# A hybrid encoder layer on eight cores: earlier loads, a re-ordered first stage, two key buffers and moved copies

## The chip, the cores and the metric

The kernel runs on all 8 cores of one Trainium2 chip. A core has TensorE (PE, with its weight loads PEld), VectorE (DVE), ScalarE (ACT), GpSimd (POOL) and SyncE (SP), which here issues transfers; POOL and ACT issue some too. Each engine runs its own instructions in order and waits on semaphores. Cores 0, 2, 4 and 6 run one program, called the head here, cores 1, 3, 5 and 7 another, called the tail. The time is that of the slowest core, in microseconds (us); lower is better.

## The reference

For each of 4 sequences of 4096 tokens and 1024 channels, cut to what matters:

```python
h = rmsnorm(x, norm_mix_pre)
q_m, k_m, v_m, i_m, f_m, o_m, q_f, k_f, v_f, f_f, g_a, g_b = split(h @ w_in)
h_a = mlstm_chunkwise(q_m, k_m, v_m, softcap(i), log_sigmoid(softcap(f)))   # 4 heads, carried state
h_a = rmsnorm_per_head(h_a) * sigmoid(o_m)
h_b = forgetting_attention(q_f, k_f, v_f, log_sigmoid(f_f))                 # 8 heads, causal
merged = sigmoid(g_a + b_a) * (h_a @ w_branch_a) + sigmoid(g_b + b_b) * (h_b @ w_branch_b)
x = x + rmsnorm(merged @ w_out)
u = causal_dwconv(rmsnorm(x) @ w_up)                                        # width 3
a, g = split(u)
x = x + rmsnorm((gelu(g) * a) @ w_down)
```

## The kernel before

Two cores share one sequence, cut into 32 blocks of 128 tokens. The head owns blocks 0 to 18 and needs nothing else. The tail owns the last 13 (and keeps one more for the convolution), but must run keys, values and the carried state over the 18 blocks before as well. Each program goes through five stages, engine by engine in the same order: the memory stage (`mem_pe`, `mem_act`, `mem_dve`, `mem_pool`, `mem_sp`), the attention stage (`fox_*`), the merge of the branches (`merge_*`), the output projection (`out_*`) and the gated MLP, here called the mixer (`ffn_*`). There is no planner at run time: the order of the work is the order in which the Python emits it, and every wait is written out.

In the memory stage a block of x is loaded by SP (`load_x`, L1318), squared on ACT (L678), its mean square goes to DVE (L912), the reciprocal root to POOL (L1244), DVE scales it (`scale`, L931), PE transposes it (L426) and DVE copies the transpose out (`xT_out`, L942). The memory weights come as 12 pieces of 1 MB (`load_w`, L1326; pieces 0, 1 hold the key weights, 2, 3 the query's, 4 to 7 the value's, 8 to 11 the output gate's). A piece is cast to bf16 on ACT (L688) or DVE (`cast`, L920), and its buffer (4 in the head) is loaded again when the cast is done. `first_sp` issues the first loads before SP branches into the head's or the tail's program; `mem_sp` issues the others behind the branch.

Queries and keys are projected for a tile of up to 4 chunks at once (`QK_proj`, L491: 4 heads each, 8 products of 512 columns for each head) and copied by ACT (`QK_out`, L719) into one buffer `qkT`. Values and output gates are projected chunk by chunk in two halves of 8 products (`V_proj`, `O_proj`, both through `project`, L461) and copied by ACT (L707, L727). A step of the loop over `STEPS` takes chunk c through `numerator(c)` (L528 to L540), then prepares chunk c+1: `scores` (L502), `k_trans` (L514), `V_proj`, `update` of the state with chunk c (L561), transposes of later blocks, `O_proj`. DVE answers with `mask_scores` (L947), `k_out` (L952), `num_norm` (from L959), `update` (L1003) and `ha_out` (L983). A step is called fresh when chunk c+1 is the first of a tile. Gate logits of a group of blocks are summed by two products (`gate_sums`, L573) that need a logarithm from ACT, passed on by DVE (`gate_log`, L1038).

At the end of the memory stage SP stores the last block of the branch's output, then transposes all of it from memory (`fox_sp`, L1649, five transfers in the head). Behind them in SP's queue stand the transposes of the attention's finished tiles (L1661). Each tile has one of two buffers `hbk`, so that DVE's `tile_end` of tile 2 waits until tile 0 has been transposed, and DVE's copies of projected keys and values (L1555), for which PE waits, stand behind it.

In the attention stage PE runs logits (L1444) three positions ahead of the weighted values (L1468); positions of one head go over query tiles (5 in the head program) and key blocks j. On the diagonal POOL masks the weights (L1642), and PE waits for it. POOL also issues, in the same order, the loads of the weights of attention head h+2 (`load_qkv`, L1310, three transfers) as soon as the last projection of head h has run, and 22 copies that cast the mixer's weights to bf16 in device memory, spread evenly over the positions (L1634 for `w_down`, 1 MB read; L1636 for `w_up`, 2 MB read).

In the mixer PE projects up with three pairs of PSUM banks in turn (L2009) and projects the blocks of the tile down (L2030), in two pairs in turn (`oset`): the pair that the next tile's first up-projection will use, and the pair 6, 7. An up-projection of a new tile waits for the block of the tile before that last used its pair.

## Time and profile before

| | us |
|---|---|
| median of 3 runs | 1611.7 (1606.87 to 1632.8) |
| the profiled execution's own time | 1611.01 |
| its span (core 2, a head, the slowest) | 1609.5 |
| spans of the head cores 0, 2, 4, 6 | 1604.0, 1609.5, 1607.2, 1604.3 |
| spans of the tail cores 1, 3, 5, 7 | 1599.4, 1597.8, 1599.6, 1599.7 |
| PE busy on core 2 | 1515.2 (94%) |
| memory, attention, merge, output, mixer stage on core 2, to about | 325, 725, 980, 1046, 1609.5 |

The span runs from the first to the last instruction of a core; the profiled execution takes 1.5 us more than the span of its slowest core. PE's busy time includes slow products: a product of 512 columns takes about 0.22 us at the full clock and 0.43 at half of it. What PE waits for is read from the views of waits, and where it waits from the timelines.

### The profile page before, as it was taken

Reading aid. Unit: us, or ns where it says so; the run is one execution under the profiler, and the core shown is the slowest. Engines: PE = TensorE matmul, PEld = TensorE weight load, DVE = VectorE, ACT = ScalarE, POOL = GpSimd, SP = SyncE. Lnnn points to the kernel's source line nnn. Section 1 sums busy time; section 2 is a strip of 40 time slices with the busy share of each in tenths; the row PEclk is TensorE's granted clock in tenths of the full one; section 3 lists DMA queues with packets and bytes.
Section 4 is the critical chain, followed back from the end, with each engine's and each line's share of the span. In section 5 each row is a group of like instructions: output and inputs, shape, how many; then the busy total and the mean of one; then the engine's idle time right before and its main releaser. Section 6 shows DMA issues by size and latency. Waiting matters only on the chain.

```text
span 1609.5 us, 29921 instructions; the slowest of 8 cores (1597.8 to 1609.5 us)
## 1 busy us (share of the span) xinstructions
PE 1515.2 (94%) x9876; PEld 817.1 (51%) x9876; DVE 774.4 (48%) x1471; ACT 817.2 (51%) x1650; POOL 476.1 (30%) x600
## 2 busy tenths in 40 slices
PE   3778899998999999999999999999999999999997
PEld 2344454565666766764444444444444444444463
DVE  3365455522333333333222224788388387387492
ACT  3456566565777777772111123666165165264261
POOL 1011012012223122222223234843344343344342
PEclk9989999999999999999999999999999999999999
DMA  7621102285564544553112235576254354354351
GB/s 244 221 84 54 34 21 40 41 139 91 72 100 65 77 73 72 115 70 108 53 53 83 75 53 164 177 266 193 66 165 138 83 164 132 104 145 118 121 175 42
DMA packets 125487, 172.59 MB, mean 107 GB/s; under 512 B 89488, under 2 KB 91792, under 8 KB 121744
## 3 DMA queue, kind: packets, MB, share of 16 engines
q1 hardware_dynamic: 94976, 144.80, 30.8%
q0 software_dynamic: 30208, 25.69, 10.8%
q8 instruction: 85, 1.39, 0.4%
q14 instruction: 74, 0.61, 0.2%
q10 hardware_dynamic: 144, 0.10, 0.0%
HBM read 166.38 MB, written 32.24 MB: 123 GB/s over the span
## 4 chain that ended last, share of the span: by engine, by line
PE 82%; DVE 4%; ACT 4%; issue 4%; SPq 2%; POOL 2%; DMA 1%; DVEq 0%; ACTq 0%; POOLq 0%
PE psum L2009 19%; PE psum L1708 16%; PE psum L2030 10%; PE psum L1430 7%; PE psum L461 6%; PE psum L1468 5%; PE psum L1444 5%; PE psum L1813 4%; PE psum L1424 4%; PE psum L491 4%; SPq L1649 2%; DVE arena L2113 1%; DMA arena<-w_mem 1%; ACT arena L749 1%; ACT arena L2052 1%
## 5 line engine op out<-in xcount | busy, mean ns | idle before, releaser
L2009 PE MATMUL psum<-arena 128*128 128x512 bf16 (+1 forms) x1760 | 362.9, 368 | 8.1 <-DVE arena L2113 7.4
L1547 ACT ACTIVATE arena<-psum,arena 128x512 bf16<-128x512 f32 (+3 forms) x472 | 282.7, 604 | 106.5 <-PE psum L1444 89.5
L2113 DVE SCALAR_TENSOR_TENSOR arena<-psum,arena 128x511 f32<-128x511 f32 (+3 forms) x440 | 306.1, 720 | 55.4 <-POOL arena L2160 26.0
L2009 PEld LDWEIGHTS psum<-arena 128*128 128x128 bf16 x1760 | 171.8, 98 | 198.4 <-issue 10.7
L1708 PE MATMUL psum<-arena 128*128 128x486 bf16 (+1 forms) x1240 | 255.1, 368 | 0.0
L1708 PEld LDWEIGHTS psum<-arena 128*128 128x128 bf16 x1240 | 120.4, 97 | 134.4
L2030 PE MATMUL psum<-arena 128*128 128x512 bf16 x836 | 181.7, 379 | 2.5 <-POOL arena L2167 2.5
L1430 PE MATMUL psum<-arena 128*128 128x512 bf16 (+1 forms) x640 | 179.9, 371 | 4.2 <-DVE arena L1555 4.2
L1468 PE MATMUL psum<-arena 128*128 128x129 bf16 x1520 | 163.9, 221 | 9.6 <-POOL arena L1642 9.6
L2167 POOL TENSOR_TENSOR arena<-arena 128x512 bf16<-128x512 f32 (+1 forms) x110 | 134.5, 1223 | 129.4 <-ACT arena L2064 129.4
L1555 DVE CAST arena<-psum 128x512 bf16<-128x512 f32 (+1 forms) x116 | 76.8, 662 | 192.2 <-PE psum L1430 152.0
L2052 ACT ACTIVATE arena<-psum,arena 128x512 f32<-128x512 f32 (+1 forms) x220 | 159.1, 758 | 8.9 <-PE psum L2009 8.9
L1444 PE MATMUL psum<-arena 128*128 128x512 bf16 (+3 forms) x472 | 159.7, 339 | 2.6 <-issue 1.5
L1468 PEld LDWEIGHTS psum<-arena 128*128 128x128 bf16 x1520 | 118.1, 98 | 77.8 <-issue 14.3
L1727 ACT ACTIVATE arena<-psum,arena 128x486 f32<-128x486 f32 (+1 forms) x77 | 51.2, 666 | 197.7 <-PE psum L1708 164.2
L1642 POOL TENSOR_TENSOR arena<-arena 128x128 bf16<-128x128 bf16 x152 | 64.1, 427 | 293.8 <-ACT arena L1547 291.2
L461 PE MATMUL psum<-arena 128*128 128x512 bf16 x608 | 142.2, 388 | 2.8 <-ACT arena L727 2.3
L1742 DVE TENSOR_TENSOR arena<-psum,arena 128x486 f32<-128x486 f32 (+1 forms) x80 | 53.0, 665 | 186.6 <-ACT arena L1727 181.1
L2030 PEld LDWEIGHTS psum<-arena 128*128 128x128 bf16 x836 | 81.6, 98 | 101.7 <-issue 4.3
L1769 POOL TENSOR_TENSOR arena<-arena 128x486 bf16<-128x486 f32 (+1 forms) x40 | 50.7, 1268 | 182.2 <-DVE arena L1742 150.1
L2064 ACT ACTIVATE arena<-arena 128x512 f32<-128x512 f32 (+1 forms) x110 | 67.1, 610 | 54.1 <-DVE arena L2113 54.1
L461 PEld LDWEIGHTS psum<-arena 128*128 128x128 bf16 x608 | 59.0, 100 | 69.5 <-issue 9.0
(145 smaller groups left out, 1580.8 us busy)
## 6 DMA issues: line engine op xcount, KB each, us to landing
arena<-wup_scr SPq DMA_DIRECT2D x110, 512.0 KB, 4.0
arena<-w_merge SPq DMA_DIRECT2D x32, 512.0 KB, 5.0
arena<-w_mem SPq DMA_DIRECT2D x12, 1024.0 KB, 7.2
wup_scr<-w_up POOLq DMA_DIRECT2D x11, 1024.0 KB, 9.7
arena<-x SPq DMA_DIRECT2D x20, 512.0 KB, 4.6
arena<-x SPq DMA_DIRECT2D x9, 1024.0 KB, 7.3
out<-arena SPq DMA_DIRECT2D x18, 512.0 KB, 3.0
arena<-w_fox POOLq DMA_DIRECT2D x24, 256.0 KB, 6.0
```

The source lines that it names most:

```text
L461: ins = e.matmul(bank(bk), lhsT=xv[:, kc, :], rhs=Wm.ap[:, kc, col:col + 512], start=(kc == 0), stop=(kc == KC - 1))
L1430: ins = e.matmul(bank(bk)[:, 0:w], lhsT=w3[:, kc, :], rhs=tv[:, kc, :], start=(kc == 0), stop=(kc == KC - 1))
L1444: e.matmul(bank(lgb)[:, 0:a.hi - a.c0], lhsT=kT[s_].ap[:, a.j * P:(a.j + 1) * P], rhs=qT[s_].ap[:, eb0 * P + a.c0:eb0 * P + a.hi], start=T ...
L1468: ins = e.matmul(bank(acc[i // 2])[:, (i % 2) * 129:(i % 2) * 129 + 129], lhsT=pt.ap[:, i * P:(i + 1) * P], rhs=vx[s_].ap[:, a.j, :], star ...
L1547: e.activation(out=pT[n % 6].ap[:, a.c0:a.hi], in_=bank(LG[n % 2])[:, 0:a.hi - a.c0], func=AF.Exp, scale=QSCALE, bias=bias_c.ap[:, n % NSH ...
L1555: e.tensor_copy(out=o_, in_=i_).then_inc(*prj_dve.inc(pc.m))
L1708: ins = e.matmul(bank(k % 2 * 4 + i)[:, 0:w], lhsT=Wd[cc % 2].ap[:, i, kc, :], rhs=src.ap[:, kc, t0:t0 + w], start=(kc == 0), stop=(kc == ...
L2009: ins = e.matmul(bank(bs[ag])[:, lo:hi], lhsT=Wup[g % NW].ap[:, kc, ag, :], rhs=xn2T.ap[:, kc, lo:hi], start=(kc == 0), stop=(kc == KC - 1))
L2030: ins = e.matmul(bank(bs[hh]), lhsT=actb.ap[:, fc, bl * P:(bl + 1) * P], rhs=Wdn(fc)[:, hh * 512:(hh + 1) * 512], start=(fc == 0), stop=(f ...
L2052: ins = e.activation(out=yb.ap[:, ag, b0:hi], in_=bank(bs[ag])[:, b0:hi], func=AF.Identity, scale=cw_pp[:, 2, ci:ci + 1], bias=cb_pp[:, ci ...
L2113: ins = e.scalar_tensor_tensor(out=yb.ap[:, ag, c0:hi], in0=bank(bs[ag])[:, c0 - sh:hi - sh], scalar=cw_pp[:, jw, ci:ci + 1], in1=yb.ap[:, ...
L2167: e.tensor_tensor(out=actb.ap[:, f, b0:hi], in0=glb[g % 2].ap[:, b0:hi], in1=yb.ap[:, 0, b0:hi], op=ALU.mult).then_inc(*act_pool.inc(g))
```

## The change

- SP: x block 4 and weight piece 1 are issued before the branch. The tail keeps block 4 in a buffer of its own, and its weight buffers are taken in another order.
- Head, before the loop: DVE computes mean squares ahead of the scalings that wait for them, copies transposes out one position later, and spreads the weight casts between the gate operations; ACT squares five blocks before its first cast. PE projects all key heads before the gate sums. Of the values and output gates only chunks 0 to 2 and chunk 0 are projected here; the values of chunk 3 and the gates of chunk 1 go into the loop's steps 2 and 0.
- Tail, before the loop: the second block is squared before the first cast; the cast of piece 1 comes behind the scaling of block 1; the key projection of block 0 comes behind the transpose of block 1.
- Loop: the keys of the next tile are projected at the end of the step before the fresh one, into a second buffer (`qkTs`); the queries stay in the fresh step. In fresh steps the gate sums come behind both output gate halves.
- Attention, POOL: the weights of head h+2 are loaded at key block 4 of the last query tile, and the mixer's copies go at key block 1 of the last three query tiles of each head.
- Mixer: the last block of every tile now uses banks 6, 7, so in tiles of three blocks the two pairs change places.

```diff
-            self.SLOT = [0, 1, 2, 3, 4, 0, 1, 2, 3, 0, 1, 2]
+            self.SLOT = [0, 1, 3, 4, 0, 1, 2, 3, 0, 1, 2, 3]
...
+    qkTs = [qkT0, Buf((wst[3] if head else xin[0]).lo, [2, 4, 512], BF16)]
+    def qkT(c):
+        return qkTs[hf.TILE_OF[c] % 2].ap
+    def next_tile(c):
+        return c + 2 < NB and own(c + 2) and lcol(c + 2) == 0
...  (mem_pe, head, before the loop)
-            QK_proj(0, (1,), (0, 1, 2))
+            QK_proj(0, (1,))
+            k_trans(0)
             gate_sums(0, SB1)
-            QK_proj(0, (1,), (3,))
-            k_trans(0)
             QK_proj(0, (0,))
             scores(0)
+            for c in range(2):
+                for hv in range(2):
+                    V_proj(c, hv)
+            O_proj(0, 0)
             for hv in range(2):
-                for c in range(4):
-                    V_proj(c, hv)
-            for ho in range(2):
-                for c in range(2):
-                    O_proj(c, ho)
+                V_proj(2, hv)
+            O_proj(0, 1)
...  (mem_pe, loop)
-            v_done, o_done = head and c < 3, head and c < 1
+            v_done = head and c < 2
...
-                    QK_proj(cn)
+                    QK_proj(cn, (0,))
...
             if s.own_n:
-                if not o_done:
-                    O_proj(cn, 0)
-                if s.late is not None:
+                O_proj(cn, 0)
+                if s.late is not None and not s.fresh:
                     gate_sums(s.late, TB)
-                if not o_done:
-                    O_proj(cn, 1)
+                O_proj(cn, 1)
+                if s.late is not None and s.fresh:
+                    gate_sums(s.late, TB)
             for b in s.tails[1:]:
                 xpose(b, SB1)
+            if next_tile(c):
+                QK_proj(c + 2, (1,))
...  (mem_act, loop, at the end of a step)
+            if next_tile(c):
+                QK_out(c + 2, (1,))
...  (mem_dve, head, before the loop)
             square_of(2)
+            square_of(3)
+            mean_squares()
             scale(2)
-            square_of(3)
+            square_of(4)
+            mean_squares()
+            scale(3)
             xT_out(2, TB)
-            scale(3)
-            square_of(4)
+            scale(4)
             xT_out(3, RB[0])
-            scale(4)
             xT_out(4, TB)
...  (first_sp)
         load_x(e, 3)
+        load_x(e, 4)
+        load_w(e, 1)
...  (fox_pool)
-            for pc in SCHED[n]:
-                if pc.last and (pc.m + 1) % NM == 0 and pc.h < 6:
-                    e.wait_ge(*prj_pe.at(pc.m))
-                    load_qkv(e, pc.h + 2)
-            g = n // PER
-            if g < NG and n % PER == PER // 3:
-                e.dma_start(out=wdn_scr[:, 2 * g:2 * g + 2, :], ...)
-            if g < NG and n % PER == PER - 2:
-                e.dma_start(out=wup_scr[:, g, :], in_=wu_d[g, :, :])...
+            if a.ti == NT - 1 and a.j == 4 and a.h < 6:
+                e.wait_ge(*prj_pe.at(NM * (a.h + 1) - 1))
+                load_qkv(e, a.h + 2)
+            if a.ti >= NT - 3 and a.j == 1 and jobs < 2 * NG:
+                g = jobs // 2
+                (w_up copy g if jobs is odd, else w_down copy g)
+                jobs += 1
...  (mixer banks)
+    def apart(ti, ib):
+        return (len(blocks_of(ti)) - 1 - ib) % 2 == 0
     def oset(ti, ib):
-        return ((6, 7), uset(NFC * (ti + 1)))[(ib + 1) % 2]
+        return (6, 7) if apart(ti, ib) else uset(NFC * (ti + 1))
...
-                if ti and f < 3 and bs == oset(ti - 1, 0):
-                    need(e, dtm_dve.at(last_with(ti - 1, 0)))
+                if ti and f == 0:
+                    need(e, dtm_dve.at(last_with(ti - 1, False)))
```

On DVE of the head, from the scaling of block 2 (first SCALAR_TENSOR_TENSOR shown) to the first cast of a weight piece on DVE (CAST 128x4x512); TENSOR_SCALAR is a mean square, COPY a transpose copied out. Before:

```order
L931 SCALAR_TENSOR_TENSOR arena<-arena 128x1024
L942 COPY arena<-psum 128x8x128
L912 TENSOR_SCALAR arena<-arena 128x1
L931 SCALAR_TENSOR_TENSOR arena<-arena 128x1024
L942 COPY arena<-psum 128x8x128
L912 TENSOR_SCALAR arena<-arena 128x1
L931 SCALAR_TENSOR_TENSOR arena<-arena 128x1024
L942 COPY arena<-psum 128x8x128
L920 CAST arena<-arena 128x4x512
```

And now:

```order
L946 SCALAR_TENSOR_TENSOR arena<-arena 128x1024
L927 TENSOR_SCALAR arena<-arena 128x1
L946 SCALAR_TENSOR_TENSOR arena<-arena 128x1024
L957 COPY arena<-psum 128x8x128
L946 SCALAR_TENSOR_TENSOR arena<-arena 128x1024
L957 COPY arena<-psum 128x8x128 x2
L935 CAST arena<-arena 128x4x512
```

The mean squares stand ahead of the copies, and each scaling no longer stands behind the copy of the block before it.

On POOL of the head, the first positions of the attention stage (TENSOR_TENSOR 128x128 is the masking of one diagonal block, four to a full tile). Before:

```order
L1634 DMA wdn_scr<-w_down 128x2048
L1642 TENSOR_TENSOR arena<-arena 128x128 x5
L1310 DMA arena<-w_fox 128x8x128 x3
L1642 TENSOR_TENSOR arena<-arena 128x128 x3
L1636 DMA wup_scr<-w_up 128x4096
L1634 DMA wdn_scr<-w_down 128x2048
L1642 TENSOR_TENSOR arena<-arena 128x128 x14
```

And now:

```order
L1649 DMA wdn_scr<-w_down 128x2048
L1656 TENSOR_TENSOR arena<-arena 128x128 x4
L1647 DMA wup_scr<-w_up 128x4096
L1656 TENSOR_TENSOR arena<-arena 128x128 x4
L1649 DMA wdn_scr<-w_down 128x2048
L1323 DMA arena<-w_fox 128x8x128 x3
L1656 TENSOR_TENSOR arena<-arena 128x128 x11
```

The three loads of `w_fox` leave the middle of a tile's masks, and the first copy of `w_up` moves ahead of the fourth tile's masks, right behind the third tile's.

On PE of the head, from the first key projection to the end of the projections before the loop (L491 and L501 are keys and queries, L573 and L583 the gate sums, L514 and L524 `k_trans`, L502 and L512 scores, L461 and L471 values and output gates). Before:

```order
L491 MATMUL psum<-arena 128x512 x24
L573 MATMUL psum<-arena 128x60
L574 MATMUL psum<-arena 128x60
L491 MATMUL psum<-arena 128x512 x8
L514 MATMUL psum<-arena 128x128 x4
L491 MATMUL psum<-arena 128x512 x32
L502 MATMUL psum<-arena 128x128 x4
L461 MATMUL psum<-arena 128x512 x96
```

And now:

```order
L501 MATMUL psum<-arena 128x512 x32
L524 MATMUL psum<-arena 128x128 x4
L583 MATMUL psum<-arena 128x60
L584 MATMUL psum<-arena 128x60
L501 MATMUL psum<-arena 128x512 x32
L512 MATMUL psum<-arena 128x128 x4
L471 MATMUL psum<-arena 128x512 x64
```

The gate sums have moved behind all keys and `k_trans`, and 32 of the 96 products of values and output gates have left this place for steps 0 and 2.

## Rows read from the trace of the kernel before

**Rows 1.** The spans and mean granted clocks of the cores.

```profile
core 2: 1609.5 us, clock 0.987
core 7: 1599.7 us, clock 0.993
```

**Rows 2.** Busy by stretch, core 2: stretch, length, PE, PEld, DVE, ACT, POOL, clock, DMA.

```profile
0.00:30.00 30.00, 6.53 (x81) 5.63 (x82) 12.18 (x19) 9.03 (x13) 4.93 (x17) 1.00 0.85 277
30.00:82.00 52.00, 42.35 (x212) 19.62 (x210) 19.92 (x34) 23.47 (x56) 1.62 (x3) 0.95 0.60 206
82.00:135.00 53.00, 39.95 (x296) 22.46 (x296) 30.11 (x84) 29.38 (x72) 6.23 (x9) 0.88 0.18 56
```

**Rows 3.** Timeline of core 2, DVE: start, duration, engine, line, [idle before <- releaser].

```profile
17.77 1.28 DVE L931 SCALAR_TENSOR_TENSOR arena<-arena 128x1024 bf16<-128x1024 f32 x1 [0.86 <-POOL arena L1244]
20.32 0.69 DVE L942 COPY arena<-psum 128x1024 bf16<-128x1024 bf16 x1 [1.27 <-PE psum L426]
21.93 1.28 DVE L931 SCALAR_TENSOR_TENSOR arena<-arena 128x1024 bf16<-128x1024 f32 x1 [0.86 <-POOL arena L1244]
29.26 1.22 DVE L920 CAST arena<-arena 128x2048 bf16<-128x2048 f32 x1
```

**Rows 4.** Timeline of core 2, SP's queue in the first 60 us.

```profile
3.41 11.64 SPq L1318 DMA_DIRECT2D arena<-x  x3
15.11 28.65 SPq L1326 DMA_DIRECT2D arena<-w_mem  x8
```

**Rows 5.** Timeline of core 2, PE, from the scores of chunk 0.

```profile
49.19 0.38 PE L502 MATMUL psum<-arena 128*128 128x128 bf16 x4 [0.95 <-ACT arena L786]
49.41 17.43 PE L461 MATMUL psum<-arena 128*128 128x512 bf16 x80
69.10 1.02 PE L461 MATMUL psum<-arena 128*128 128x512 bf16 x4 [2.27 <-ACT arena L727]
70.63 4.33 PE L461 MATMUL psum<-arena 128*128 128x512 bf16 x12 [0.51 <-DVE arena L920]
```

**Rows 6.** PE's waits, core 2, 60 to 365 us: total, times, longest.

```profile
PE psum L561 <- DVE arena L959: 9.3, 5, 3.8
PE psum L573 <- DVE arena L1038: 5.8, 2, 2.9
PE psum L439 <- DVE arena L1026: 1.3, 1, 1.3
```

**Rows 7.** PE's waits, core 2, 365 to 725 us.

```profile
PE psum L1468 <- POOL arena L1642: 9.6, 7, 1.8
PE psum L1430 <- DVE arena L1555: 4.2, 1, 4.2
```

**Rows 8.** PE's wait of the same kind on core 4, another head.

```profile
PE psum L1430 <- DVE arena L1555: 1.7, 1, 1.7
```

**Rows 9.** Timeline of core 2, POOL in the attention stage.

```profile
352.76 0.42 POOL L1642 TENSOR_TENSOR arena<-arena 128x128 bf16<-128x128 bf16 x1 [0.20 <-ACT arena L1547]
373.98 2.69 POOL L1310 DMA_DIRECT2D arena<-w_fox  x3 [1.21 <-PE psum L1424]
```

**Rows 10.** The chain of waits, core 2, around 347 to 365 us: start, duration, what.

```profile
346.91 10.47 SPq L1649
357.42 4.88 SPq L1649
362.40 2.44 DMA arena<-arena
```

**Rows 11.** The w_down copies (L1634), core 2: issue to landing.

```profile
DMA to landing us min/median/max: 5.0/6.8/13.3
```

**Rows 12.** The w_up copies (L1636), core 2: issue to landing.

```profile
DMA to landing us min/median/max: 7.9/9.7/11.2
```

**Rows 13.** PE's waits on core 1, a tail, in its first 135 us and the mixer.

```profile
PE psum L461 <- DVE arena L920: 5.7, 1, 5.7
PE psum L2009 <- DVE arena L2147: 7.5, 2, 3.8
```

More of the change, by code:

```diff
@@ L791, in mem_act @@
         if head:
-            square(0)
-            square(1)
+            for b in range(5):
+                square(b)
             cast(0)
-            for b in range(2, 5):
-                square(b)
             gate_tanh(0)
@@ L882, in mem_act @@
             if s.own_n:
-                if not o_done:
-                    O_out(cn, 0)
-                if s.late is not None:
+                O_out(cn, 0)
+                if s.late is not None and not s.fresh:
                     gate_weights(s.late)
@@ L888, in mem_act @@
                 square(s.tails[0] + 2)
-            if s.own_n and not o_done:
+            if s.own_n:
                 O_out(cn, 1)
+                if s.late is not None and s.fresh:
+                    gate_weights(s.late)
             for b in s.tails[1:]:
@@ L1357, in mem_sp @@
         else:
[L1358 to L1359 removed]
+            for b in range(5, 8):
                 load_x(e, b)
```

123 lines of the change are left out of this document (60 added, 63 removed).

## The prediction

> **What bounds the kernel now.** I read the view of cores first: the slowest core is a head, and the tails end 9.8 us earlier, core 7 latest of them [rows 1]. A change to the heads alone can therefore win 9.8 us before the tails set the end; both programs have to be summed. The view by stretch comes next: a core of 1609.5 us with PE busy for 1515.2 (94%) can win only where PE waits. The reader is to see the memory stage: PE is busy for 6.5 of the first 30 us, 42.4 of the next 52 and 40.0 of the next 53, and the granted clock there is 0.95 and 0.88, so that some products run at half the clock, 1.2 GHz [rows 2]. The timelines show what PE waits for before the loop [rows 3 to 5], the views of waits what it waits for in the loop and in the attention stage [rows 6, 7]. The chain of waits shows one more place, SP's queue of transposes between the two stages [rows 10]. In the mixer the heads have tiles of four blocks, whose banks stay as they were, and a last tile of three with no tile behind it: nothing there for them.
>
> The sum is made against the profiled execution: 1611.0 us, 1.5 above its span, and 0.7 under the median of the runs, 1611.7.
>
> **The heads, part by part.**
>
> *A. Up to the first scores.* From one scaling to the next DVE takes 21.93 − 17.77 = 4.16 us, of which 1.28 are the scaling and 0.69 the copy; the rest is the way through PE (1.27 idle) and through POOL (0.86) [rows 3]. From the scaling of block 2 to the first cast go 29.26 − 17.77 = 11.5 us, for 3 × 1.28 + 3 × 0.69 = 5.9 us of work. In the new order the mean squares and roots stand ahead, and only two PE waits can remain: 5.9 + 2 × 1.3 = 8.5, 3.0 less. The constants' copy and one mean square leave the way to the first two scalings, which I estimate at 1.5 more. Then all keys run in one piece, without the wait of the gate sums between them; another 1. Sum −5.5, with −7 as the end if every wait goes and 0 as the other: block 4 and piece 1 are already on the way, yet the second piece of the queries cannot be cast before SP has issued it (a rival below).
>
> *B. From the scores to the loop.* Here PE takes 17.43 us for 80 products, 0.218 each, so 1.74 for a half of 8. The twelve halves end at 70.63 + 4.33 = 74.96, which is 25.5 us after 49.41; at 0.218 they would take 20.9. The other 4.6 are the wait of 2.27 for a gate's copy on ACT, one of 0.51, and products at half clock [rows 5]. Now 8 halves: 13.9, plus 1.5 for the copy of the first gate half behind the state's scaling on ACT, 15.4. That is −10.1, of which 7.0 are only moved. Bounds: −11.6 and −7.0.
>
> *C. The four moved halves* come back in steps 0 and 2: at most 4 × 1.74 = +7.0. In these steps PE waits for DVE before the state's update, five waits of 9.3 us together, the longest 3.8 [rows 6]; a moved half fills such a wait only where it stands ahead of it, as one value half of chunk 3 does. The gate halves of chunk 1 come behind the update, in the rest of a step that DVE and ACT pace. I take half, +3.5; ends 0 and +7.0.
>
> *D. The gate sums in fresh steps.* PE waits twice for the logarithm, 5.8 us, the longest 2.9 [rows 6]. One half of an output gate (1.74) now runs first: −3.4. No gain if the logarithm is that much later, so 0 is the other end. Behind the sums nothing but the early logits waits; the weights they make are used a step later.
>
> *E. The keys a step sooner.* 32 products (7.0 us) move from each fresh step ahead of it, work for work. What can go is the wait before the fresh step's numerator, such as the 1.3 us of the gate logits [rows 6], at four tiles of which some don't wait: −2. What can come is a wait for the two projection banks, since ACT's copies now stand behind a square and a transpose of the old step; I bound it by 1 us a tile. Ends −4 and +4. The second buffer costs no time; in the head it is a weight buffer that is free by then.
>
> *F. POOL's loads.* PE waits 7 times for a mask, 9.6 us [rows 7]. Six of the waits are the three loads of one attention head: POOL spends 2.69 us on them, and waits for PE's projection 1.21 us before, with masks of the same tile behind them [rows 9]. At key block 4 of the last query tile there are 12 positions without a mask to come, and the projection has run seven positions before. −8.5; ends −9.6 and −4.
>
> *G. What is late next.* After the last block SP transposes the whole branch, and the attention's first tile stands behind that in SP's queue: it lands at 362.40 + 2.44 [rows 10]. PE waits 4.2 us for it on core 2 [rows 7], 1.7 on core 4 [rows 8]. One of these transposes took 10.47 us, its neighbour 4.88 [rows 10]: in that one the first w_down copy ran, with 13.3 us to landing against a median of 6.8 [rows 11]. So a copy of 1 MB cost a transpose 5.6 us. The change puts the first w_up copy, of 2 MB, right behind the masks of the third tile, which end at 353.2 [rows 9], before the last two transposes; until now it came after 374. Twice 5.6 would be +11.2. But only part of it lies before the transpose that PE needs, and core 4 waits less than half as long as core 2; +5, with ends 0 and +11.2. Where later copies fall, a transposed tile has at least twelve positions until it is needed: nothing.
>
> Sum of the heads: −5.5 − 10.1 + 3.5 − 3.4 − 2 − 8.5 + 5 = −21.0, so 1609.5 − 21.0 = 1588.5.
>
> **The tails.** Before the loop PE waits 5.7 us for the cast of weight piece 1 [rows 13], whose load was issued only behind SP's branch. Issued before it, the piece comes earlier, and block 1 no longer stands behind that cast on DVE. −9, from this wait and the later blocks that follow it; the ends are −3, if the other pieces come later by as much, and −12. In the mixer PE waits twice, 7.5 us, for the last block of a tile of three [rows 13]. With that block in banks 6, 7 the next tile starts at once, but its fourth up-projection then waits for the convolution, whose work queues behind the block's normalisation; half is left, −3.7. Sum 1599.7 − 12.7 = 1587. Heads and tails come out level, and the slowest of eight then tends up by a microsecond or so: 1588.5 + 1.5 + 1 = **1591 us**, 1.2% under before.
>
> **A rule against part A.** In the head SP's queue goes quiet after block 3: the entry that begins with it lasts until 15.05, and the next weight piece is issued at 15.11 [rows 4], although nothing in the program holds SP but the branch. The Trainium skill (Runtime: NRT & Kernel Launch, Instruction fetch mechanics) says why a branch can cost: a jump out of what is loaded forces a fetch by DMA before the engine goes on. No row here shows that fetch by itself. If SP's gap is a wait behind the loads that it has queued, the 1.5 MB more make it 5 to 6 us longer at the 277 GB/s of the first 30 us [rows 2], and the time is that of rival 2, 1596.5; if the gap is the branch alone, the sum stays 1591. The page names a fetch and no queue ahead of it, so by the page it would be 1591.
>
> **The rivals.**
> 1. *The transposes take the whole price.* G is +11.2 and PE runs slowly after the longer wait, 2 more. Heads 1596.7, time about 1598. For it: 10.47 against 4.88. Against it: the copy begins when more than half of the 10.47 us is over, and heads differ by 2.5 us in this wait [rows 7, 8]. Chance 0.17.
> 2. *SP comes back late.* The pieces of the queries and values wait for it, so A is 0 and the tails gain only 3 before the loop. Heads 1594, tails 1593; time 1596.5. For it: the gap of [rows 4]. Against it: the same bytes move in the same order, and four buffers are free. Chance 0.13.
> 3. *The steps take all that is moved, and the early keys wait for banks* (the change does not do what it says): C +7, E +4. Heads −11.5, time 1600. For it: the steps are paced by DVE. Chance 0.12.
> 4. *Slower.* The transposes of [rows 10] hardly move while POOL's copies run, and every copy of a head's first tiles does this to DVE's `tile_end`. To be slower than before the stall must be over 21 + 5 = 26 us, so more than two whole w_up copies of 9.7 us [rows 12] must stop them. Priced at three, 29 us in place of 5: time 1591 + 24 = 1615. Against it: under the first copy the transpose still moved, at about half speed. By the Trainium skill (DMA: Bandwidth & Descriptors, Queues, rings and completion order) the DMA engines take turns between queues, packet by packet, which speaks against it too. Chance 0.03.
> 5. *All ends meet low:* the heads lose 30, the tails 16; then the tails set the time, 1583.7 + 1.5, about 1585. Chance 0.08.
>
> **How the numbers follow.** My forecast has 0.47. The range holds cases 1 to 3 and 5 with their own spread: from 1579, under case 5, to 1605, above case 3. Two per cent, 32 us, is what a measurement of this kernel can tell from no change. Faster by that means under 1579.5: both programs would need it, the tails 20 us and more, and their two large waits here make 13.2 together. 0.04. Slower by 2% needs case 4 and half as much again: 0.02. Within 2%: 0.94.
>
> **What would show it.** A: the scores of chunk 0 at about 43.7 instead of 49.2. B and C: the first numerator near 59, the second step's end 10 us earlier than before. D: the two waits for the logarithm at 1.2 each. F: no wait of PE for a mask over 1 us. G: the last transposes of the branch lengthened, and PE's wait behind them near 9 instead of 4.2. Tails: no wait of PE for piece 1 over 2 us, and two waits at tile changes in the mixer halved. The forecast is wrong if the heads' first scores are not earlier, or if the wait of G is over 15 us.

## The result and the profile after

The changed kernel takes 1591.35 us, the median of 4 runs (1589.92 to 1594.45), where 1591 was forecast. Against the runs of the kernel before on the same chip the ratio is 0.9891, with a 95% interval of 0.9856 to 0.9927. That is 1.1% less time: the interval lies wholly below 1, but the gain is smaller than the 2% from which the prediction counts a kernel as faster.

In what follows a span "of the heads" or "of the tails" is the median over those cores in all runs of a kernel, cores and runs that were disturbed left out. Line numbers after the change are 10 to 18 higher than before it: L512 are the scores, L538 to L550 the numerator, L571 the state's update, L583 the gate sums, L1663 the transposes of the branch, L2027 the up-projection. In the runs further down they shift by a few lines more.

The view of cores of the profiled execution, a head and a tail; it answers [rows 1]:

```profile
core 5: 1588.5 us, clock 0.995
core 6: 1590.1 us, clock 0.993
```

Heads and tails now end together: 1585.7 and 1587.9 us, where they ended at 1604.7 and 1599.1 before (the runs of the kernel before beside x1). The heads won 19 us, the tails 11.

The timeline of PE on core 2, from the scores of chunk 0 to its first numerator (start, duration, engine, line, idle time before); it answers [rows 5]:

```profile
44.87 0.38 PE L512 MATMUL psum<-arena 128*128 128x128 bf16 x4 [0.95 <-ACT arena L798]
45.09 7.93 PE L471 MATMUL psum<-arena 128*128 128x512 bf16 x35
54.37 2.75 PE L471 MATMUL psum<-arena 128*128 128x512 bf16 x12 [1.35 <-DVE arena L935]
57.51 3.61 PE L471 MATMUL psum<-arena 128*128 128x512 bf16 x16 [0.39 <-ACT arena L739]
60.96 0.27 PE L538 MATMUL psum<-arena 128*128 128x256 bf16 x1
```

The scores come 4.3 us earlier than in [rows 5], and from them to the numerator go 16.1 us instead of 25.6. The wait of 1.35 for the cast of a weight piece is new.

The waits of PE on core 2, first from 60 to 365 us, then from 365 to 725 (total, times, longest); they answer [rows 6, 7]:

```profile
PE psum L571 <- DVE arena L974: 11.0, 5, 3.8
PE psum L1442 <- DVE arena L1567: 7.9, 1, 7.9
...
PE psum L501 <- ACT arena L739: 3.6, 2, 1.8
...
PE psum L583 <- DVE arena L1053: 2.4, 2, 1.2
PE psum L524 <- ACT arena L785: 2.1, 2, 1.1
...
PE psum L1480 <- POOL arena L1656: 0.2, 1, 0.2
```

The waits for the logarithm are 1.2 each, as forecast, and of the seven waits for masks one of 0.2 us is left. Three waits are new or longer: `k_trans` for the bank of the gate sums (L524), the early keys for their banks (L501), and the attention's first tile (L1442), 7.9 for 4.2. On cores 0, 4 and 6 that one is 6.0, 4.5 and 10.8.

Of the tail, on core 1, the first update of the state (timeline of PE) and the wait of PE for the convolution in the mixer; they answer [rows 13]:

```profile
49.42 0.27 PE L571 MATMUL psum<-arena 128*128 128x256 bf16 x1 [0.30 <-ACT arena L719]
...
PE psum L2027 <- DVE arena L2131: 4.7, 2, 3.0
```

Before, this update came at 57.94 and PE waited there for piece 1. The two waits of 3.8 for a block's normalisation are gone; in their place PE waits 3.0 and 1.7 for the convolution. The mixer's part of the span is 393.0 us in the mean of the four tails, where it was 398.3.

### The profile page after: what moved, and what is told of

The parts are those of the page before. It is cut to its first block, busy times and chain, and to the rows that moved or that the text cites. A ratio compares the mean times of both kernels' runs of the same rounds, so it can differ in the third digit from the quotient of the medians.

```text
span 1590.1 us, 29921 instructions; the slowest of 8 cores (1583.9 to 1590.1 us)
## 1 busy us (share of the span) xinstructions
PE 1505.4 (95%) x9876; PEld 813.3 (51%) x9876; DVE 773.6 (49%) x1471; ACT 817.6 (51%) x1650; POOL 478.5 (30%) x600
## 4 chain that ended last, share of the span: by engine, by line
PE 83%; DVE 4%; ACT 4%; issue 3%; DMA 2%; SPq 2%; POOL 1%; DVEq 0%; ACTq 0%; POOLq 0%
PE psum L2027 20%; PE psum L1722 16%; PE psum L2048 10%; PE psum L1442 7%; PE psum L471 5%; PE psum L1480 5%; PE psum L1456 5%; PE psum L501 4%; PE psum L1827 4%; PE psum L1436 4%; SPq L1663 2%; DVE arena L2131 1%; DMA arena<-x 1%; DMA arena<-arena 1%; ACT arena L2070 1%
## 5 line engine op out<-in xcount | busy, mean ns | idle before, releaser
L2027 PE MATMUL psum<-arena 128*128 128x512 bf16 (+1 forms) x1760 | 362.9, 368 | 9.9 <-DVE arena L2131 7.4
L2027 PEld LDWEIGHTS psum<-arena 128*128 128x128 bf16 x1760 | 171.8, 98 | 200.2 <-issue 12.4
L1442 PE MATMUL psum<-arena 128*128 128x512 bf16 (+1 forms) x640 | 179.9, 371 | 10.8 <-DVE arena L1567 10.8
L471 PE MATMUL psum<-arena 128*128 128x512 bf16 x608 | 139.1, 382 | 1.7 <-DVE arena L935 1.3
L1783 POOL TENSOR_TENSOR arena<-arena 128x486 bf16<-128x486 f32 (+1 forms) x40 | 50.7, 1269 | 182.2 <-DVE arena L1756 150.1
L471 PEld LDWEIGHTS psum<-arena 128*128 128x128 bf16 x608 | 58.1, 99 | 66.8 <-issue 4.8
```

The source lines that it names most:

```text
L471: ins = e.matmul(bank(bk), lhsT=xv[:, kc, :], rhs=Wm.ap[:, kc, col:col + 512], start=(kc == 0), stop=(kc == KC - 1))
L1442: ins = e.matmul(bank(bk)[:, 0:w], lhsT=w3[:, kc, :], rhs=tv[:, kc, :], start=(kc == 0), stop=(kc == KC - 1))
L2027: ins = e.matmul(bank(bs[ag])[:, lo:hi], lhsT=Wup[g % NW].ap[:, kc, ag, :], rhs=xn2T.ap[:, kc, lo:hi], start=(kc == 0), stop=(kc == KC - 1))
```

## The experiments

Most of them undo or move one thing in the changed kernel; x8, x9 and x12 look for a better one. A time is that of the slowest of both programs, so each verdict rests on the spans of the program that was edited.

| run | heads | tails | median time |
|---|---|---|---|
| changed kernel | 1585.7 | 1587.9 | 1591.4 (4 runs) |
| x1: first w_up copy later | 1578.3 | 1585.2 | 1589.4 (3) |
| x2: gate sums between | 1587.8 | 1587.6 | 1594.6 (3) |
| x3: keys in the fresh step | 1584.8 | 1586.8 | 1590.8 (2) |
| x4: POOL's schedule of before | 1589.4 | 1585.6 | 1593.2 (3) |
| x5: two loads behind the branch | 1585.9 | 1588.2 | 1591.4 (3) |
| x6: banks of before | 1585.2 | 1590.8 | 1595.5 (3) |
| x7: four halves ahead | 1595.2 | 1585.7 | 1600.2 (7) |
| x8: x1 and halo early | 1574.6 | 1582.5 | 1587.8 (3) |
| x9: x8, arms exchanged | 1575.8 | 1587.6 | 1591.5 (5) |
| x10: x7 and filled | 1591.7 | 1586.2 | 1594.8 (3) |
| x11: two w_up copies first | 1586.5 | 1586.6 | 1591.7 (6) |
| x12: x8 and addition later | 1576.8 | 1588.0 | 1594.3 (6) |

Runs x1 to x4 shared a chip, as did x5 to x8 and x9 to x11. Programs that an experiment left alone show how far a span moves by itself: the median of unchanged tails lay between 1585.2 and 1587.9.

**x1, the w_up copy.**

```diff
-            if a.ti >= NT - 3 and a.j == 1 and jobs < 2 * NG:
+            if a.ti >= NT - 3 and a.j == 1 and jobs < 2 * NG and not (head and n < NSH and a.ti == NT - 2):
```

> The changed kernel, but in the heads the first w_up copy (2 MB) does not go at the fourth tile of attention head 0; it goes one position later in the list, at the fifth tile, about where the kernel before had it. The w_down copy at the third tile stays. Theory (G): this copy stretches the last transposes that stand ahead of the attention's first transposed tile, so PE's wait for DVE's copy there (7.9 us on core 2, 10.8 on core 6) falls to 1 to 5 us, as before the change, and the heads end 4 to 8 us earlier (about 1580); the tails stay near 1587 and set the time, 1588 to 1590. Rival (the transposes are late for another reason, SP's queue or the branch's own end): the wait stays at 8 to 11 us and the heads do not move by more than 1 us.

Windows of 340 to 372 us on core 6 (stretch, length, busy time of PE, PEld, DVE, ACT, POOL, then clock and DMA), the changed kernel first, then x1:

```profile
340.00:372.00 32.00, 21.22 (x212) 14.91 (x210) 5.88 (x16) 14.40 (x25) 4.89 (x8) 0.84 0.79 95
...
340.00:372.00 32.00, 30.72 (x319) 21.95 (x321) 9.89 (x27) 23.51 (x40) 7.89 (x15) 1.00 0.69 94
```

PE's wait for the first transposed tile is 1.1, 2.0, 3.1 and 1.0 us on the four heads, in place of 6.0, 7.9, 4.5 and 10.8. The heads end 7.4 us earlier, 5.5 by the wait; the rest I put down to the clock, which on core 6 falls to 0.84 where PE is idle for 10.8 us and stays at 1.00 here. The theory holds, but what the copy stretches differs from head to head. The last transpose of the branch in SP's queue, and behind it the landing of the tile's own transpose (chain of waits), on cores 0 and 6 of the changed kernel, then on core 6 of x1:

```profile
339.59 8.58 SPq L1663
348.28 2.46 DMA arena<-arena
...
337.16 7.06 SPq L1663
344.32 10.03 DMA arena<-arena
...
336.25 3.96 SPq L1663
340.31 3.29 DMA arena<-arena
```

On cores 0 and 2 the branch's last transpose is longer (8.6 us for 4.0), on core 4 the tile's own (7.7 for 3.3), on core 6 both. The time moves by 2.0 us only, since the tails set it.

**x11, the same question from the other side.** In the heads the copies 0 and 1 of `w_up` stand first, ahead of those of `w_down`:

```diff
+                if head and jobs < 4:
+                    g, up = jobs % 2, jobs < 2
```

> The changed kernel, but in the heads the first four copies stand in the order w_up 0, w_up 1, w_down 0, w_down 1: both copies that run beside the branch's last transposes now read 2 MB, 1 MB more in all. Theory (G, by the amount copied): the wait of PE for the first transposed tile, 7.3 us in the mean of the four heads now and 1.8 without the 2 MB copy (run x1), grows by half of that difference, to about 10; the heads end 2 to 4 us later, about 1589, and the time is 1592 to 1595. Rival 4 of the prediction (the transposes hardly move while such copies run): the wait grows to 15 us and more, heads 1594 and later. A third (only the copy right beside the last two transposes counts): the wait stays near 7.

The wait on core 0:

```profile
PE psum L1442 <- DVE arena L1567: 8.0, 1, 8.0
```

The other heads waited 8.1, 6.8 and 8.1: 7.8 in the mean for 7.3. One MB more made the wait 0.5 us longer, not 2 to 4, as the third reading has it. Its reason is not shown, though. The transpose beside the added MB, the fourth of five, does take longer (9.1 us in the mean of the heads for 7.0), and so does the last (8.7 for 7.1); but the tile's own transpose lands after 2.5 us on all four heads, where it took 2.5, 2.5, 7.7 and 10.0, and the two nearly cancel. In two of the six runs two heads each ended 12 to 16 us later than their median; the profiled execution, which is another run, shows nothing of it. A trace of x7 (below) shows a head that ended as late.

**x2, the gate sums.**

```diff
-                if s.late is not None and not s.fresh:
+                if s.late is not None:
                     gate_sums(s.late, TB)
                 O_proj(cn, 1)
-                if s.late is not None and s.fresh:
-                    gate_sums(s.late, TB)
```

and the same in ACT's order.

> The changed kernel with one part undone: in fresh steps the gate sums stand between the two output gate halves again. Prediction's term D: the two waits of PE for the logarithm go back from 1.2 to 2.9 us each, so the heads end 3.4 us later. Theory from the two traces: the saved wait had only moved (DVE waits 8.9 instead of 5.9 us for the gate copy, and then PE for DVE's numerators and for the transpose bank), so the heads end 0 to 2 us earlier, and DVE's wait for the gate copy is back near 6 us. Time within 2 us of the changed kernel either way.

Windows of the fresh step and the one behind it on core 6, the changed kernel first, then x2:

```profile
103.30:122.80 19.50, 17.38 (x125) 9.22 (x122) 8.00 (x23) 10.95 (x24) 1.56 (x2) 1.00 0.04 4
122.80:138.40 15.60, 10.67 (x100) 6.31 (x97) 8.72 (x28) 11.32 (x33) 2.11 (x3) 1.00 0.29 98
...
105.50:128.80 23.30, 19.34 (x121) 10.01 (x120) 8.76 (x28) 13.33 (x31) 2.11 (x3) 0.89 0.10 34
128.80:141.50 12.70, 11.14 (x101) 6.84 (x100) 8.15 (x23) 9.34 (x25) 1.56 (x2) 0.94 0.19 64
```

DVE's wait for ACT's copy of the gate sums on core 0, the changed kernel, then x2:

```profile
DVE arena L1060 <- ACT arena L785: 8.9, 3, 3.4
...
DVE arena L1056 <- ACT arena L783: 5.9, 3, 2.1
```

The theory from the traces missed, though DVE's wait is back at 5.9 as it said, and the 3.4 of the prediction is nearer. In the changed kernel the fresh step is shorter by 3.8 us and the next one longer by 2.9, because DVE waits longer for the gate copy (3.0 us more in three waits on core 0) and `k_trans` for its bank (2.1 in two). But with the longer waits back the granted clock falls to 0.89 and 0.94, and the products of those steps run partly at 1.2 GHz. From the first numerator to that of chunk 12 the heads need 182.7 us in the mean of four, against 180.4: the move is worth 2.3, some 1.1 where the clock holds (core 0) and 3.6 where it does not (core 6).

**x3, the keys.** `QK_proj(cn, (0,))` is `QK_proj(cn)` again and the early calls are gone, on PE and on ACT.

> The changed kernel with one part undone: keys and queries of a tile are projected together in the fresh step again (the second buffer stays, unused ahead of time). Prediction's term E: heads 2 us later (ends: 4 earlier to 4 later). Theory from the two traces: the early keys bring nothing in the heads, since ACT's copies of them stand between output gates and keys (PE waits 3.6 us for the projection banks, new) and the step behind is paced by DVE; the heads end within 1 us of the changed kernel, and those 3.6 us are gone. The tails have the same loop: within 1 us too.

The 3.6 us of L501 are gone (0.4 is left), and the same twelve chunks take 179.4 us in the mean (178.2 to 181.0 on single heads), 1.0 less than with the early keys. The theory holds: the second buffer and the early step bring the heads nothing. Whether they cost that 1.0 is not settled, since the heads of x3 differ by more.

**x4, POOL.** `fox_pool` is that of the kernel before.

> The changed kernel with one part undone: POOL issues the loads of the attention weights as soon as the last projection of a head has run, and the mixer's copies spread evenly, as the kernel before did. Terms F and G together: PE's seven waits for masks come back, 9.6 us, and the wait for the first transposed tile falls from 8 to 11 us to 1 to 5; heads 9.4 - 5 = about 4 us later, 1590 to 1592. Rival (the mask waits are covered by other waits, F is nothing): heads 4 to 6 us earlier. Tails by either: within 2 us.

The waits of PE for masks on core 0, from 365 to 725 us:

```profile
PE psum L1481 <- POOL arena L1655: 8.1, 6, 1.8
```

With one of 1.5 ahead of that stretch it is 9.6 again, and the wait for the first tile is 1.2 us there and 0.5 on core 2. The heads end 3.7 us later than in the changed kernel, as expected, and 11.1 later than in x1, which keeps all of the new schedule but one copy. So the new schedule wins 11 and the one copy takes back 7.4. x4 also puts the mixer's other copies back, so the 11 is not the loads' alone; 9.4 of it are the waits for masks.

**x5, the two loads.** `load_x(e, 4)` and `load_w(e, 1)` go back behind the branch.

> The changed kernel with one part undone: x block 4 and weight piece 1 are issued behind SP's branch again. Tails: theory from the traces (the cast of piece 1 paced the first projections): the state's first update comes 6 to 9 us later and the tails end as much later, 1593 to 1597, and set the time, about 1596. Rival (the re-ordered casts and scalings alone made the tails' prologue shorter): tails within 2 us of the changed kernel. Heads: SP's queue should show its gap after block 3 again, the next issue near 15 us instead of without a gap; the first scores of chunk 0 then 0 to 2 us later, since piece 1 is cast only at about 30 us anyway. Rival of the prediction (term A rests on these loads): scores 4 us later, back at 48 to 49.

Timelines of core 1: the cast of piece 1 on DVE (idle time and its cause in brackets) in the changed kernel, then in x5, and PE's first update in x5:

```profile
22.14 1.23 DVE L935 CAST arena<-arena 128x2048 bf16<-128x2048 f32 x1 [1.20 <-DMA arena<-w_mem]
...
23.88 1.23 DVE L935 CAST arena<-arena 128x2048 bf16<-128x2048 f32 x1 [4.94 <-DMA arena<-w_mem]
...
51.41 0.27 PE L571 MATMUL psum<-arena 128*128 128x256 bf16 x1 [0.29 <-ACT arena L719]
```

The theory missed. The update comes at 51.6 us in the mean of the four tails, against 49.8 in the changed kernel and 57.7 before (the traces of x1 to x4, x6 and x7, which leave this part of the tails alone, have 48.7 to 49.7): the loads are worth 2 to 3 us, and the 6 that x5 keeps against the kernel before are left for the orders on ACT, DVE, POOL and PE, which no run undoes. The rival comes nearer: by their spans the tails lose 0.3 us against the changed kernel and 2.5 against x7 on the same chip. The heads' scores of chunk 0 come at 45.1 for 45.0, so there the loads are worth nothing. SP's first issue behind the branch on cores 0, 2, 4 and 6 is at 11.4, 14.2, 14.2 and 14.1 us in x5, and at 16.8, 13.1, 16.4 and 10.1 with both loads ahead of it.

**x6, the mixer's banks.** `oset` and its waits are those of the kernel before.

> The changed kernel with the mixer's banks as before: in tiles of three blocks the last block shares its pair with the next tile's first up-projection. Prediction: tails 3.7 us later; by the two traces 4.9 later (two waits of 3.8 for the normalisation come back, and the waits of 3.0 and 1.7 for the convolution at the same places go or shrink). Rival: the waits for the convolution stay behind the others, and tails end 7.5 us later. Heads: nothing (within 1 us).

PE's waits on core 1 in the mixer:

```profile
PE psum L2023 <- DVE arena L2161: 7.5, 2, 3.8
...
PE psum L2023 <- DVE arena L2127: 3.0, 1, 3.0
```

The tails end 5.1 us later than those of x7, which are unchanged and ran beside them, but only 2.9 later than the changed kernel's; the mixer's part of the span takes 399.6 us in the mean of the four tails for 393.0. The heads stay. So the banks are worth 3 to 7 us: the theory's 4.9 lies within and so does the prediction's 3.7, and the rival's 7.5 just outside.

**x7, the four halves ahead of the loop again.** They stand behind the other eight, and steps 0 and 2 leave them out.

```diff
             O_proj(0, 1)
+            for hv in range(2):
+                V_proj(3, hv)
+            for hv in range(2):
+                O_proj(1, hv)
```

> The changed kernel, but in the heads the values of chunk 3 and the output gates of chunk 1 are projected before the loop again, behind the other eight halves (order of the eight as changed). Terms B and C: the first numerator comes 7 us later (near 68), and of that steps 0 and 2 give back 3.5 by the prediction, so the heads end 3.5 us later. Theory from the traces: step 0 is 2 us shorter and step 2 1.5 to 3.5 us shorter, so the heads end 2 to 4 us later. Rival (the loop's steps are paced by DVE, so moving work between them is free of cost or gain for PE): steps do not shorten, heads 7 us later.

Windows of the first three steps on core 2 (from numerator to numerator), the changed kernel, then x7:

```profile
61.00:74.70 13.70, 8.77 (x81) 5.32 (x81) 9.15 (x24) 8.81 (x21) 2.12 (x3) 0.88 0.23 65
74.70:85.60 10.90, 7.16 (x83) 4.83 (x81) 7.97 (x25) 7.55 (x20) 2.11 (x3) 1.00 0.39 121
85.60:104.00 18.40, 16.53 (x115) 8.73 (x114) 9.29 (x25) 10.06 (x27) 1.53 (x2) 1.00 0.24 73
...
66.90:78.60 11.70, 4.28 (x65) 3.59 (x64) 7.83 (x23) 8.12 (x20) 1.96 (x3) 0.78 0.21 65
78.60:91.90 13.30, 9.98 (x86) 6.47 (x83) 9.57 (x25) 7.23 (x20) 2.26 (x4) 0.68 0.32 110
91.90:112.10 20.20, 15.14 (x104) 7.71 (x101) 8.94 (x25) 8.39 (x23) 1.52 (x2) 0.92 0.24 66
```

All three expectations missed on the low side: the heads end 9.5 us later. The first numerator comes 6 us later, and the loop, with 32 products less in it, does not get shorter but longer, by 3.4 us up to chunk 12. Steps 1 and 2 are longer though their work is the same or less. What differs is the clock: PE is busy for 4.28 of 11.70 us in x7's step 0, and in step 1 it is granted 0.68.

The profiled execution shows one thing more. Its core 0 ended at 1617.9 us, the other heads at 1594.8 to 1600.9. The last two of the branch's transposes on core 0 (chain of waits), and PE's two longest idle times (timeline):

```profile
341.53 24.86 SPq L1675
366.43 15.67 SPq L1675
...
371.55 0.61 PE L1468 MATMUL psum<-arena 128*128 128x512 bf16 x1 [17.21 <-issue]
386.25 1.44 PE L1454 MATMUL psum<-arena 128*128 128x384 bf16 x4 [14.10 <-DVE arena L1579]
```

The two transposes take 40.5 us together, on the other heads 10.1 to 20.1, and the `w_up` copy issued at 347.2 lands after 33.8 us, for 9.7 on core 2. PE waits 14.1 us for the first transposed tile, and before it stands still for 17.2 us without a wait that the profile shows. Why this happens on one head and not on the others stays open.

**x10, is it the clock?** x7, and at the places of the missing halves the same products into a bank that nobody reads.

```diff
+        def fill(c, col):
+            ...
+            for kc in range(KC):
+                e.matmul(bank(bk), lhsT=xv[:, kc, :], rhs=Wm.ap[:, kc, col:col + 512], start=(kc == 0), stop=(kc == KC - 1))
```

> The kernel of run x7 (values of chunk 3 and output gates of chunk 1 of the heads projected before the loop) with 32 added products: at the places in steps 0 and 2 where the changed kernel projects these four halves, the heads repeat the same products into a bank that nothing reads (7.0 us at 0.218 us each). It computes the same output and does more work than x7. Theory (the moved halves keep PE's granted clock up: 0.88 to 1.00 in the changed kernel's first five steps, 0.68 to 1.00 in x7's): the clock is 0.95 to 1.00 again from step 1 on, the five steps are as long as the changed kernel's, and the heads end 1 to 4 us earlier than x7's, 1591 to 1594, in spite of the added work. Rival (the steps are long in x7 for an order of ACT's or DVE's work, not for the clock): the added products fill waits at best, and the heads end 0 to 7 us later than x7's, 1595 to 1602.

The same three steps of x10 on core 2:

```profile
66.90:80.60 13.70, 8.64 (x81) 5.42 (x81) 9.11 (x24) 7.71 (x19) 2.11 (x3) 0.88 0.23 66
80.60:91.50 10.90, 7.16 (x83) 4.83 (x81) 7.91 (x24) 7.55 (x20) 2.11 (x3) 1.00 0.40 120
91.50:110.00 18.50, 16.64 (x118) 8.80 (x118) 9.31 (x25) 8.40 (x23) 1.53 (x2) 1.00 0.26 73
```

With 32 useless products more, the heads end 3.5 us earlier than in x7, and the twelve chunks take 180.4 us in the mean of the four heads, as in the changed kernel, for 183.8. The steps have the lengths and clocks of the changed kernel again. The order of ACT and DVE is that of x7, so the steps were long for the clock. The theory holds.

**x8, a version against both.** x1, and DVE computes the halo of the next tile ahead of the last block's normalisation.

```diff
                 for nb_ in next_blocks(ti, ib):
                     scale_x1(e, nb_)
+                if eb == bl[-1]:
+                    halo(ti + 1)
                 mean_square(e, 66 + eb, dsq_act.at(eb), dms_dve, eb)
```

> A version meant to beat both kernels: the changed kernel, with the first w_up copy one slot later in the heads (as in the run x1) and, in the mixer of both programs, DVE's three operations on the halo of the next tile (2.7 us, the longest 2.2) moved from the start of the tile to just ahead of the last block's normalisation of the tile before, where DVE is idle for 7 us. Theory: the fourth up-projection of a tile waits for the convolution (PE: 3.0 and 1.7 us in the tails, 7.4 in five waits in the heads), which waits for these three operations; the waits fall to 0 to 1 us each, tails end 3 to 5 us earlier (about 1582), heads 4 to 7 us earlier than with x1 (about 1573), time about 1584. Rival (the normalisation, not the halo, delays the convolution): the waits stay and nothing moves against x1, 1589.

Timelines of core 3: PE's wait in the changed kernel, then DVE's first convolution of the same tile in x8:

```profile
1412.80 4.38 PE L2027 MATMUL psum<-arena 128*128 128x384 bf16 x26 [2.98 <-DVE arena L2131]
...
1407.65 6.83 DVE L2132 SCALAR_TENSOR_TENSOR arena<-psum,arena 128x383 f32<-128x383 f32 x11 [2.75 <-POOL arena L2181]
```

The wait goes from 3.0 to 1.3 us, and no further, since POOL's residual addition is next in the way. The heads end at 1574.6, 3.7 before x1, the tails at 1582.5. The runs took 1587.2 to 1588.0 us, against 1589.9 to 1594.5 of the changed kernel, measured apart; by ratio to the kernel before it is 0.9880 (0.9856 to 0.9904), not apart from 0.9891 and level with x1's 0.9879. It is faster than the kernel before, and likely, but not surely, than the changed one: x9 and x12, which contain it, repeat the heads' gain (1575.8, 1576.8) and not that of the tails (1587.6, 1588.0).

**x9, the arms of the branch exchanged** on all engines, on top of x8.

> The version of run x8 with one more edit: on every engine the branch between the two programs has its arms exchanged, so that the tail's program stands first and the head's second. In the trace of x8 POOL's first memset of the program's own comes at 3.6 us in a head and at 12.5 us in a tail, and ACT's first square, which waits for it, at 5.8 and 14.7. Theory (the way into the second arm costs the 9 us): the two numbers change places, the tails' first update of the state (47 to 50 us) comes 4 to 9 us earlier and the tails end as much earlier, about 1576; the heads, whose second and third blocks of x land only at 10 and 15 us, lose 2 to 6 us and end at 1577 to 1580; time about 1582. Rival (POOL in the tail is late for another reason, its own loads or the place of the core): nothing changes places, time 1588 as x8.

POOL's first own instruction (L1243) on core 0, a head, and core 1, a tail, in x8, then the same in x9:

```profile
3.64 0.20 POOL L1243 MEMSET arena<- 128x128 f32 x1 [2.94 <-issue]
...
12.46 0.20 POOL L1243 MEMSET arena<- 128x128 f32 x1 [11.76 <-issue]
...
11.32 0.20 POOL L1243 MEMSET arena<- 128x128 f32 x1 [10.62 <-issue]
...
3.40 0.20 POOL L1243 MEMSET arena<- 128x128 f32 x1 [2.71 <-issue]
```

The places change, so the second arm costs 8 to 9 us at the start. It is the way behind the branch: in x8 POOL takes the branch at 3.5 us on core 0 and at 3.4 on core 1. But the tails win nothing: on core 3 DVE scales block 0 at 8.44 us instead of 16.47, and then waits 4.6 us for piece 1, whose cast starts at 21.38 as against 21.30. The first update comes at 49.3 in the mean, for 49.0. The heads' scores come 4.4 us later. The theory was right on the branch and wrong on what it is worth.

**x12, POOL's addition later**, on top of x8: the addition for a tile's last block stands behind the first `fix` of the next tile.

> The version of run x8 (arms of the branch as in both kernels) with one more edit in the mixer of both programs: POOL's residual addition for the last block of a tile (2.35 us) moves behind its first halo addition of the next tile (0.2 us). In the trace of x8, core 3, the addition runs from 1405.0 to 1407.3, DVE's first convolution of the tile waits 2.75 us for POOL and starts at 1407.7, and PE then waits 1.3 us for it at each of two tile changes. Theory: DVE starts 2.1 us earlier, PE's two waits of 2.7 us together in the tails and of 1.4 to 3.3 in the heads go to under 0.5, the tails end 2 to 3 us earlier (about 1580), the heads 1 to 3 (about 1572), time 1585 to 1586. Rival (the addition is only pushed into POOL's next gap and delays the products of the activations there): the waits for the convolution go, as many for POOL come, time 1588 as x8.

PE's longest wait for up-projections on core 3:

```profile
PE psum L2027 <- DMA arena<-wup_scr: 6.9, 2, 4.1
```

The waits for the convolution are gone on cores 1, 3 and 7 (core 5 keeps one of 2.4), but PE waits 5.5 to 6.9 us for `w_up` loads there, for 1.6 to 3.0 in x8, and the tails end at 1588.0. The chip was 2 us slower with the kernel before, too. Whether the addition helps is not settled: 0.9875 (0.9844 to 0.9906).

## Why the prediction was right, and where it was not

The sum came out, 1591 for 1591.35, because the large terms held and the misses inside two groups cancelled.

- *A*: −5.5 forecast, −5.2 measured (the scores at 50.2 and 45.0 in the mean of four heads). The working named only orders, and x5 bears it out as far as the loads go, which add nothing; no run undoes the orders themselves.
- *B*: −10.1 forecast, −8.8 measured (24.9 and 16.1 us in the mean of the heads from scores to numerator).
- *C, D, E* together: −1.9 forecast, −1.8 measured (from the first numerator to that of chunk 12, 182.2 and 180.4). One by one they were wrong. E brings nothing in place of −2, by x3 even +1.0: what the text held against it, a wait for the banks, is what came. D brings −2.3 for −3.4 (x2): part of the wait moved on to DVE's gate weights and the bank of the sums, behind which the text saw only the early logits. With that +1.0 for E, −0.5 is left for C by difference, and −3.4 when x7 undoes it alone; the two don't agree, and parts that act through the clock need not add up. Either way the +3.5 is the step that failed. I counted moved products as time, less what fits into a wait. x7 and x10 show that the first two steps run at a granted clock of 0.65 to 0.78 on the four heads without them, and the second at 1.00 with them: work put into an idle step lets the other products run at 2.4 GHz, and here it cost nothing.
- *F*: −8.5 forecast, −11.1 by x4 against x1. The masks' waits are 9.4 of it, forecast with one left over; for the other 1.7 no run separates the loads from the copies, whose places x4 puts back too.
- *G*: +5 forecast, +7.4 by x1. The wait itself grew by 5.1 in the mean of the heads (2.2 to 7.3); what I left out is the clock behind it, the "2 more" that stood only in rival 1. The mechanism held: a transpose beside the copy takes longer, though on cores 4 and 6 the tile's own, which the text did not name. The price was misread. The 13.3 us to landing of [rows 11] belong to the second `w_down` copy, issued at 378.4 right behind the `w_up` copy; the first, beside the transpose of 10.47, took 12.0. And that 10.47 was core 2's alone: on cores 0, 4 and 6 of the same trace the same transpose took 6.1 to 6.8 us, with the copy issued at the same place. So the 5.6 us for 1 MB was one head's figure, and that +5 came near is partly luck.
- *The tails*: −12.7 forecast, −11.2 measured by spans. Of the −9 before the loop −7.9 came (57.7 to 49.8). Of the two reasons given the early issue of piece 1 is the smaller (2 to 3 by x5); the orders, in which block 1 passes ahead of its cast, are left with the other 6. The mixer gave 5.3 for 3.7 by the two traces.

The rivals. Rival 1, the transposes at full price, came nearest on core 6, where the wait grew from 1.1 to 10.8 us; in the profiled execution that head ended at 1590.1, the other three at 1584.4 to 1586.1. Rival 2, SP late behind its branch, fell: A came whole, and the first issue behind the branch is 0.6 us later than in x5 in the mean of the heads (14.1 and 13.5), not 5 to 6. But the gap is not the branch either. SP's instructions at the line of the branch, on core 2 of the changed kernel (count, duration in ns, start):

```profile
L2359 SPq TENSOR_LOAD <-partition_id_ptr x1: 1219/1219/1219, 6.8 to 6.8; - x1
L2359 SPq TENSOR_LOAD <-partition_id x1: 4779/4779/4779, 8.1 to 8.1; - x1
```

SP spends the gap in two reads of its core's number, 6.0 us here and 3.3 to 9.8 on the other heads; the branch then comes at 13.0 and the next issue at 13.1. That nothing holds SP but the branch was a misreading, and why the reads take so long is not shown. The Trainium skill (Runtime: NRT & Kernel Launch, Instruction fetch mechanics) speaks of a fetch where a jump leaves what is loaded. In the heads, whose arm stands first, the trace shows no such time; in the second arm it agrees: on core 1 of x8 POOL takes the branch at 3.4 us and starts its arm at 12.5. Rival 3 had the waits of the early keys right, at most +1 of its +4, and was wrong in the moved halves. Rival 4, transposes that hardly move while copies run, did not set the time, but core 0 of x7 shows a case of it: 40.5 us for two transposes, and a head 22 us late. x11's two long runs have no trace. Rival 5, all ends low, did not come: the heads won 19 us of its 30, the tails 11 of 16.

## What to carry to other kernels

Before you count moved work as time, look at the granted clock of the step that takes it: where an engine is idle for half of a step, extra products can be free and a saved product worth nothing. A removed wait is won only if the next engine in the chain was not late as well, so read the waits of the engine that answers. And where two programs set the time together, an edit of one shows in its spans and hardly in the time: x1 won 7.4 us in the heads and 2.0 in the result.

## What the runs showed of the hardware

- Adding 32 products that nobody reads made the first twelve chunks 3.4 us shorter, at a granted clock of 1.00 in place of 0.68 in the step behind the first of them (x10 against x7).
- A program's second arm starts 8 to 9 us later than its first on POOL (x9), and this was hidden in the tails behind a weight piece whose cast starts at 21.4 and 21.3 us on core 3 in either order.
- SP's two reads of its core's number ahead of the branch took 3.3 to 9.8 us in the heads of the changed kernel; on POOL they took 2.2 to 2.3 on cores 0 and 1 in x8, and 7.0 on core 4 of the changed kernel.
- A copy of `w_up` beside the last transposes cost the heads 7.4 us (x1); it lengthened the branch's last transpose from 4.0 to 8.6 us on two heads and the landing of the tile's own from 3.3 to 7.7 and 10.0 on the others. In one execution of x7 two transposes beside it took 40.5 us on one head, 10.1 to 20.1 on the rest.
